# Hybrid trunk on 8 cores: opening, weight casts, passage and end reordered, tile 2's x fetched ahead of weight piece 3

## The diff under test

- SyncE issues the load of tile 2's x ahead of weight piece 3.
- VectorE: tree(0) ahead of cast_alow; norm_h(0) ahead of cast 0, norm_h(1) ahead of cast 1, norm_h(2) ahead of cast 4; setup_waug behind cast 1. Pieces 15, 17, 19 and 21 are cast on ScalarE, between its gates; 20, 22 and 23 move ahead in VectorE's list. setup_ws is two calls, the one for the prompt earlier.
- TensorE: ones_direct(2) ahead of gla_v(1, 0); setup_ws ahead of the gates, setup_wsum ahead of gla_g(0, 1). ScalarE takes norm_rs(2) ahead of gla_v(1, 0). BANKS stays, so the calls that trade places trade banks.
- GpSimd's loads of w_out wait for VectorE's cast of piece 20, for that of piece 19 before.
- Passage: mlp_vs and gla_Sbf(NT - 1) behind mlp_ug(0, 1).
- End: the last half of z on VectorE; ScalarE's root of tile 15 ahead of the squares of tile 16's last half; tile 16's output in quarters, stored in turn from SyncE and ScalarE; tile 15's store in two halves.

```diff
@@ -27,7 +27,7 @@
 WB0 = 13
 WA_ORDER = (2, 3, 4, 5, 0, 1, 6, 7)
 WB_ORDER = (2, 3, 4, 5, 0, 1, 6, 7)
-A_CAST = ("dve", "dve", "act", "dve") + ("dve", "act", "dve", "dve") * 3 + ("dve",) * 8
+A_CAST = ("dve", "dve", "act", "dve") + ("dve", "act", "dve", "dve") * 2 + ("dve", "act") * 5 + ("dve",) * 2
 
 BANKS = "012345670123546071235460721354607215346072154307643062715347015346234720156034721635407243516702317062435170246327056143714563207514326031476520152760"
 
@@ -321,7 +321,7 @@
     vv_pe, bn_dve, lnr_act, vn_dve, wsR_dve, vs_dve = [sem(n) for n in (
         "vv_pe", "bn_dve", "lnr_act", "vn_dve", "wsR_dve", "vs_dve")]
     gg_pe, sg1_act, u_pe, u_dve = [sem(n) for n in ("gg_pe", "sg1_act", "u_pe", "u_dve")]
-    mix_pe, mc_dve, z_pool = sem("mix_pe"), sem("mc_dve"), sem("z_pool")
+    mix_pe, mc_dve, z_pool, z_dve = sem("mix_pe"), sem("mc_dve"), sem("z_pool"), sem("z_dve")
     x2g_pool = sem("x2g_pool")
     y_pe, x2_dve, sqf_act, treef_pool, onesf_pe, rsf_act, yo_dve = [sem(n) for n in (
         "y_pe", "x2_dve", "sqf_act", "treef_pool", "onesf_pe", "rsf_act", "yo_dve")]
@@ -371,7 +371,7 @@
             "u": lambda: (u_dve, 2 * t + j + 1),
             "mix": lambda: (mc_dve, 2 * t + j + 1),
             "y": lambda: (x2_dve, 2 * t + j + 1),
-            "onesf": lambda: (yo_dve, 8 * t + (2 if t == NT - 1 else 8)),
+            "onesf": lambda: (yo_dve, 8 * t + (4 if t == NT - 1 else 8)),
         }[kind]()
 
     def fresh(pe, kind, at):
@@ -685,7 +685,11 @@
             ps = fresh(pe, "y", (t, j))
             if t == 0:
                 weights_B(6 + j)
-            pe.wait_ge(z_pool, 2 * t + 2)
+            if t == NT - 1:
+                pe.wait_ge(z_pool, 2 * t + 1)
+                pe.wait_ge(z_dve, 1)
+            else:
+                pe.wait_ge(z_pool, 2 * t + 2)
             project_T(ps, zT[t % 2], w_out_B[6 + j], 0).then_inc(y_pe, 1)
 
         def ones_f(t):
@@ -706,9 +710,9 @@
         gla_v(0, 0)
         gla_gate_up(0)
         gla_alow(1)
+        ones_direct(2)
         gla_v(1, 0)
         gla_gate_up(1)
-        ones_direct(2)
         gla_alow(2)
         gla_v(2, 0)
         gla_gate_up(2)
@@ -720,14 +724,14 @@
         gla_v(3, 0)
         gla_gate_up(3)
         gla_v(3, 1)
+        setup_ws()
         gla_g(0, 0)
         gla_g(1, 0)
         gla_g(2, 0)
-        setup_ws()
         gla_g(3, 0)
-        gla_g(0, 1)
         setup_wsum(0)
         setup_wsum(1)
+        gla_g(0, 1)
         gla_g(1, 1)
         gla_g(2, 1)
         gla_g(3, 1)
@@ -890,9 +894,10 @@
 
         load_x(0)
         load_x(1)
-        for i in range(4):
+        for i in range(3):
             load_wA(i)
         load_x(2)
+        load_wA(3)
         for i in range(4, 8):
             load_wA(i)
         load_x(3)
@@ -944,16 +949,21 @@
                 sp.wait_ge(vs_dve, 4)
                 sp.dma_start(out=vs_d, in_=vs_buf).then_inc(vs_out, 16)
             if t == NT - 1:
+                for j in (0, 2):
+                    sp.wait_ge(yo_dve, 8 * t + j + 1)
+                    sp.dma_start(out=y_d[t][:, 256 * j:256 * j + 256],
+                                 in_=flat(yo[t % 2])[:, 256 * j:256 * j + 256]).then_inc(y_out[t % 2], 16)
+            elif t == NT - 2:
                 for j in range(2):
-                    sp.wait_ge(yo_dve, 8 * t + j + 1)
+                    sp.wait_ge(yo_dve, 8 * t + 4 * j + 4)
                     sp.dma_start(out=y_d[t][:, half(j)], in_=flat(yo[t % 2])[:, half(j)]).then_inc(y_out[t % 2], 16)
             else:
                 sp.wait_ge(yo_dve, 8 * t + 8)
                 sp.dma_start(out=y_d[t], in_=flat(yo[t % 2])).then_inc(y_out[t % 2], 16)
             if t > 0 and t + NX < NT:
                 load_x1(t + NX)
-        sp.wait_ge(y_out[(NT - 1) % 2], 16 * ((NT + 1) // 2) + 16)
-        sp.wait_ge(y_out[NT % 2], 16 * (NT // 2))
+        sp.wait_ge(y_out[(NT - 1) % 2], 16 * ((NT + 1) // 2) + 48)
+        sp.wait_ge(y_out[NT % 2], 16 * (NT // 2) + 16)
         sp.wait_ge(vs_out, 16)
         sp.wait_ge(stp_out, 16)
         for i in range(NSB):
@@ -1140,8 +1150,8 @@
         norm_sq(2)
         gla_v(0, 0)
         gla_softplus(0)
+        norm_rs(2)
         gla_v(1, 0)
-        norm_rs(2)
         gla_softplus(1)
         cast_A(5)
         gla_v(2, 0)
@@ -1159,11 +1169,15 @@
         gla_enc(1)
         cast_A(13)
         gla_gate(0, 0)
+        cast_A(15)
         gla_gate(1, 0)
         gla_gate(2, 0)
+        cast_A(17)
         gla_gate(3, 0)
         gla_gate(0, 1)
+        cast_A(19)
         gla_gate(1, 1)
+        cast_A(21)
         gla_gate(2, 1)
         gla_gate(3, 1)
         exp_table(1)
@@ -1235,9 +1249,13 @@
                 exp_table(NT - 2)
         mlp_sqf(NT - 2, 1)
         mlp_sqf(NT - 1, 0)
+        mlp_rsf(NT - 2)
         mlp_sqf(NT - 1, 1)
-        mlp_rsf(NT - 2)
         mlp_rsf(NT - 1)
+        for j in (1, 3):
+            act.wait_ge(yo_dve, 8 * (NT - 1) + j + 1)
+            act.dma_start(out=y_d[NT - 1][:, 256 * j:256 * j + 256],
+                          in_=flat(yo[(NT - 1) % 2])[:, 256 * j:256 * j + 256]).then_inc(y_out[(NT - 1) % 2], 16)
 
     @block.vector
     def _(dve):
@@ -1272,10 +1290,12 @@
             dve.wait_ge(cst_in, 16)
             dve.tensor_copy(out=ident_bf[:, :], in_=ident).then_inc(ident_dve, 1)
 
-        def setup_ws():
+        def setup_ws_p():
             dve.wait_ge(ws_in, 16)
             dve.tensor_tensor(out=wsT_p[:, :, :], in0=wsall[:, :, :], in1=mask_p.unsqueeze(1).to_broadcast([128, 4, 128]),
                               op=ALU.mult).then_inc(ws_dve, 1)
+
+        def setup_ws_s():
             dve.wait_ge(ws_pe, 1)
             dve.tensor_tensor(out=wsT_s[:, :, :], in0=banks[bk("ws", 0)][:, 0:512].rearrange("p (a b) -> p a b", a=4),
                               in1=mask_s.unsqueeze(1).to_broadcast([128, 4, 128]), op=ALU.mult).then_inc(ws_dve, 1)
@@ -1519,6 +1539,14 @@
                 dve.tensor_tensor(out=mc[:, 4 * j:4 * j + 4, :], in0=m_ps.rearrange("p (a b) -> p a b", a=4),
                                   in1=C_p[:, 4 * j:4 * j + 4, :], op=ALU.add).then_inc(mc_dve, 1)
 
+        def mlp_z_last():
+            t, j = NT - 1, 1
+            dve.wait_ge(mc_dve, 2 * t + 2)
+            dve.wait_ge(u_dve, 2 * t + 2)
+            dve.wait_ge(y_pe, 2 * t - 2)
+            dve.tensor_tensor(out=zT[t % 2][:, 4 * j:4 * j + 4, :], in0=mc[:, 4 * j:4 * j + 4, :], in1=ug[:, 4 * j:4 * j + 4, :],
+                              op=ALU.mult).then_inc(z_dve, 1)
+
         def mlp_x2(t, j):
             dve.wait_ge(y_pe, 2 * t + j + 1)
             dve.tensor_tensor(out=xB(t)[:, half(j)], in0=xB(t)[:, half(j)], in1=banks[bk("y", (t, j))][:, 0:512],
@@ -1532,9 +1560,9 @@
                 dve.wait_ge(y_out[t % 2], 16 * (t // 2))
             if t == NT - 1:
                 dve.wait_ge(x2g_pool, 2)
-                for j in range(2):
-                    dve.tensor_tensor(out=yo[t % 2][:, 4 * j:4 * j + 4, :], in0=x2g[:, 4 * j:4 * j + 4, :],
-                                      in1=banks[bk("onesf", t)][:, 128:256].unsqueeze(1).to_broadcast([128, 4, 128]),
+                for j in range(4):
+                    dve.tensor_tensor(out=yo[t % 2][:, 2 * j:2 * j + 2, :], in0=x2g[:, 2 * j:2 * j + 2, :],
+                                      in1=banks[bk("onesf", t)][:, 128:256].unsqueeze(1).to_broadcast([128, 2, 128]),
                                       op=ALU.mult).then_inc(yo_dve, 1)
                 return
             for k in range(8):
@@ -1542,19 +1570,19 @@
                                          in1=banks[bk("onesf", t)][:, 128:256], op0=ALU.mult, op1=ALU.mult).then_inc(yo_dve, 1)
 
         setup_vectors()
+        tree(0)
         cast_alow()
-        tree(0)
-        setup_waug()
+        norm_h(0)
         cast_A(0)
-        norm_h(0)
-        cast_A(1)
         gla_alow(0)
         norm_h(1)
+        cast_A(1)
+        setup_waug()
         cast_A(3)
         gla_alow(1)
         gla_scan(0)
+        norm_h(2)
         cast_A(4)
-        norm_h(2)
         gla_scan(1)
         gla_alow(2)
         cast_A(6)
@@ -1568,23 +1596,20 @@
         cast_A(11)
         gla_scan(3)
         setup_ident()
+        setup_ws_p()
         cast_A(12)
-        setup_ws()
         cast_A(14)
-        cast_A(15)
+        setup_ws_s()
         cast_A(16)
+        cast_A(18)
         setup_C(0)
-        cast_A(17)
-        cast_A(18)
+        cast_A(20)
         setup_C(1)
-        cast_A(19)
-        cast_A(20)
+        cast_A(22)
         gla_qe(0)
-        cast_A(21)
+        cast_A(23)
         gla_qe(1)
-        cast_A(22)
         gla_qe(2)
-        cast_A(23)
         gla_qe(3)
         gla_ke(1)
         gla_ke(0)
@@ -1655,14 +1680,14 @@
         mlp_vn(0)
         mlp_wsR(0)
         norm_h(NT + 1)
-        mlp_vs()
-        gla_Sbf(NT - 1)
         gla_x1(NT - 1, 0)
         mlp_ug(0, 0)
         mlp_mc(0, 0)
         mlp_mc(0, 1)
         gla_x1(NT - 1, 1)
         mlp_ug(0, 1)
+        mlp_vs()
```

(5 more changed lines are left out.)

## The program it belongs to

```python
h = rmsnorm(x, norm_g[0])                        # layer 0: gated linear attention
q, k, v, gate, a_low = split(h @ w_in)           # widths 512, 512, 1024, 1024, 16
log_a = log_sigmoid(a_low @ w_a_up + b_a_up) / 16
S_t = diag(exp(log_a_t)) S_{t-1} + k_t^T v_t ; o_t = q_t S_t      # 4 heads, 128 x 256
x = x + (rmsnorm(o, g_onorm) * silu(gate)) @ w_out
h = rmsnorm(x, norm_g[1])                        # layer 1: token-mixing MLP, chunks of 128
u, v, gate = split(h @ w_in2, 3)
v = layernorm(v)                                 # rows of the sample chunk are an output
z = u * (tril(ws) @ v + bs) * silu(gate)         # 4 groups
x = x + z @ w_out2
y = rmsnorm(x, norm_final)
```

## The kernel as it stood

| | us |
|---|---|
| median of 3 runs | 606.16 (605.88 to 607.0) |
| the profiled execution's own time | 607.94 |
| its span (slowest core, 7) | 606.2 |
| spans of the 8 cores | 601.6 to 606.2 |
| PE / VectorE / ScalarE / GpSimd busy | 583.8 / 431.9 / 333.5 / 214.1 |

### Profiler output for the unedited kernel

One profiled execution on the slowest core, in us unless ns is written; L12 is line 12 of the kernel. 1 busy time (PEld: TensorE's weight loads), 2 busy tenths in 40 slices (PEclk: granted clock), 3 DMA queues, 4 the chain that ended last, 5 costly groups with the idle time before them and its releaser, 6 DMA issues.

```text
span 606.2 us, 20162 instructions; the slowest of 8 cores (601.6 to 606.2 us)
## 1 busy us (share of the span) xinstructions
PE 583.8 (96%) x7458; PEld 466.5 (77%) x7458; DVE 431.9 (71%) x967; ACT 333.5 (55%) x675; POOL 214.1 (35%) x240
## 2 busy tenths in 40 slices
PE   5799899999999999999999999999999999999995
PEld 4445878667776677778777878888888888888884
DVE  2576687877777777776558877777777777777764
ACT  3474382986677666774566444444444444444442
POOL 1001520333331233313444134444444544444424
PEclk8799899999999999999999999999999999999999
DMA  8998911557667675752657940022222122222011
GB/s 246 335 263 267 168 41 41 206 165 194 176 165 196 181 204 167 251 155 29 130 127 149 192 149 2 37 71 72 72 71 72 70 71 72 72 72 70 37 72 71
DMA packets 26001, 78.85 MB, mean 130 GB/s; under 512 B 2929, under 2 KB 5105, under 8 KB 25906
## 3 DMA queue, kind: packets, MB, share of 16 engines
q1 hardware_dynamic: 18720, 66.86, 33.6%
q0 software_dynamic: 6784, 10.49, 12.7%
q10 hardware_dynamic: 402, 0.22, 0.2%
HBM read 61.30 MB, written 26.74 MB: 145 GB/s over the span
## 4 chain that ended last, share of the span: by engine, by line
PE 90%; DVE 4%; DMA 2%; issue 2%; ACT 1%; ACTq 0%; POOL 0%; DVEq 0%; POOLq 0%
PE ps L450 49%; PE ps L443 28%; DMA main<-gla_w_a_up 2%; PE ps L617 1%; PE ps L508 1%; PE ps L582 1%; PE ps L592 1%; PE ps L681 1%; PE ps L600 1%; PE ps L585 1%; DVE main L1306 1%; PE ps L624 1%; PE ps L529 1%; PE ps L519 1%; PE ps L561 1%
## 5 line engine op out<-in xcount | busy, mean ns | idle before, releaser
L450 PE MATMUL ps<-main 128*128 128x128 bf16 x5440 | 321.0, 220 | 3.7 <-DVE main L1247 2.3
L450 PEld LDWEIGHTS ps<-main 128*128 128x128 bf16 x5440 | 311.1, 98 | 9.2 <-issue 4.8
L443 PE MATMUL ps<-main 128*128 128x512 bf16 x816 | 190.0, 383 | 1.2 <-DVE main L1247 0.8
L443 PEld LDWEIGHTS ps<-main 128*128 128x128 bf16 x816 | 76.7, 98 | 86.3 <-issue 5.2
L1101 ACT ACT_TABLE_LOAD x16 | 20.5, 1283 | 119.8 <-DVE main L1465 119.8
L1721 POOL TENSOR_TENSOR main<-main 128x1024 bf16<-128x1024 f32 x13 | 30.7, 2365 | 156.3 <-ACT main L1000 156.3
L1748 POOL TENSOR_TENSOR main<-main 128x512 f32<-128x512 f32 x16 | 20.4, 1274 | 104.5 <-ACT main L1117 104.5
L1054 ACT ACTIVATE main<-ps 128x256 bf16<-128x256 f32 x64 | 23.7, 386 | 53.7 <-PE ps L585 53.7
L1743 POOL TENSOR_TENSOR main<-main 128x512 bf16<-128x512 f32 x34 | 43.0, 1267 | 22.3 <-DVE main L1519 12.8
L1711 POOL TENSOR_TENSOR main<-main 128x512 f32<-128x512 f32 x30 | 38.1, 1269 | 21.3 <-ACT main L990 21.2
L1461 DVE BATCH_NORM_STATS2 main<-ps 128x6 f32<-128x512 f32 x34 | 23.7, 698 | 29.9 <-PE ps L443 29.9
(11 more groups left out here) (133 smaller groups left out, 774.2 us busy)
## 6 DMA issues: line engine op xcount, KB each, us to landing
main<-w_gla SPq DMA_DIRECT2D x24, 512.0 KB, 7.9
main<-x SPq DMA_DIRECT2D x17, 512.0 KB, 5.4
main<-st SPq DMA_DIRECT2D x16, 512.0 KB, 5.2
x_kept<-main SPq DMA_DIRECT2D x16, 512.0 KB, 6.0
sts<-main SPq DMA_DIRECT2D x16, 512.0 KB, 6.0
main<-w_cmlp POOLq DMA_DIRECT2D x32, 256.0 KB, 8.1
main<-x_kept SPq DMA_DIRECT2D x16, 512.0 KB, 3.9
y<-main SPq DMA_DIRECT2D x16, 512.0 KB, 2.9
```

The costliest lines, as they stand in the source:

```text
L443: done = pe.matmul(ps[:, 0:512], lhsT=hT[:, kt, :], rhs=w3[:, kt, c0:c0 + 512], start=(kt == 0), stop=(kt == 7))
L450: done = pe.matmul(ps[:, col(r)], lhsT=w3[:, kt, c0 + r * 128:c0 + r * 128 + 128], rhs=hT[:, kt, :], start=(kt == 0), stop=(kt == 7))
```

## Expected

The kernel was taken as bound by PE's matmuls, only PE's waits being movable. Core 6, then last, sums 604.5 - 2.35 - 0.7 - 0.4 + 0.5 = 601.5; set between 603.2 and 601.5, the forecast was 602.3, own range 600.8 to 604.2.

## Timing with the edit

The kernel now needs 0.61% less time.

The changed kernel took 603.75 us, the median of 11 runs (602.81 to 611.97), the kernel before 607.69 beside it, median of 11 (605.88 to 609.63). The ratio is 0.9939 with an interval of 0.9922 to 0.9956; on the 606.16 of the runs shown that is 602.5. It is faster, by 0.6 to 0.8%.

The account below looks back on a forecast made before the run.

Parts of the forecast that it names:

- Key product: PE's wait for piece 23's cast ahead of the key product goes, as ACT takes four casts: -2.35 us.
- Half clock behind the stall: The half-rate spell on core 7 behind the key product's wait goes: -1.6 us there, 0 on core 6.
- ACT's casts: Four more casts on ACT, at most 5.7 us between 42 and 56, fit among its gates: 0.
- w_out's loads: Released near 53, they delay pieces 21 to 23 by 1 to 3 us, set against those pieces' earlier issue: 0.
- The opening: Start up to alow(2): earlier sums, less half clock behind v(0,0); -1.7 on core 7, -0.4 on core 6, -0.4 taken.
- The exchange: Tile 2's x loads ahead of piece 3, delaying piece 3; without it v(0,0) would end up to 1.7 us earlier.
- The passage: mlp_vs and gla_Sbf moved behind ug(0,1) remove PE's wait of 0.7 for POOL's z: -0.7 us, bounds -0.7 and 0.
- The end: Order on ACT shows 0.2, products in quarters cost 0.3, smaller store lands no sooner: together +0.5 us, bounds -0.7 and +1.0.
- z's gain: At the end, y(16,0) starts 0.7 us earlier with z on DVE, but PE waits for tile 15's tree instead: swallowed.
- (a): Rival: the clock stays full behind v(0,0), some 2.1 us less in all, 600.2 us; chance 0.15.
- (b): Rival: the key product still waits, as w_out's loads fall on pieces 21 to 23: 605.3 us; chance 0.12.
- (c): Rival: ACT loads a table at each change between Silu and the casts' Identity, between 42 and 56: 610.1 us; chance 0.05.

Follow-up runs that it names:

- x1_after: The changed kernel, unaltered, measured again beside the kernel before: 603.35 us against 608.67, ratio 0.9919.
- y1: The kernel before with only the change's casts on ACT, setup_ws and setup_wsum order, DVE's cast order and w_out's load condition: 603.16 us against 607.8, 0.9915.
- z1: The changed kernel with the last half of z on POOL again, a single run: 602.14 us.
- x3: The changed kernel with 12 filler matmuls ahead of each of pieces 1, 2 and 3 in v(0,0): 601.89 us, 0.9893 of the kernel before.
- x2: The changed kernel with weight piece 3 again loaded ahead of tile 2's x: 602.04 us, 0.9903 of the kernel before.
- z3: The changed kernel with mlp_vs and gla_Sbf ahead of the x1 and gate products again, a single run: 603.93 us.
- x4: The changed kernel with the squares of tile 16's last half ahead of tile 15's root again: 603.31 us, 0.9924 of the kernel before.
- z2: The changed kernel with tile 16's output in two halves, the second stored from ACT, a single run: 603.28 us.
- after: The changed kernel's first profile, its profiled execution taking 604.82 us.

## Looking back

### Why the prediction was right, and where not

The forecast was 602.3 for 602.5 measured, or 601.2 by x1_after's ratio. By spans it was 601.5 for the last core, and x1_after has 600.9. That the number fits so closely is in part luck. The step from 601.5 to 602.3 took the profiled execution (607.94) for a slow one against a median of 606.16, which is of three runs; the median of eleven is 607.69, so it was an ordinary one. The sum's own 4.7 us are a ratio of 0.992, the forecast's 3.9 one of 0.994, and the two measurements, 0.9939 and 0.9919, do not choose between them. The list of the cores also had a core between the two that I followed, with the same half clock behind the stall:

```profile
core 2: 605.8 us, clock 0.988
```

By the prediction's terms it comes to 605.8 - 2.35 - 1.6 - 0.7 + 0.5 = 601.7 with nothing from the opening, beside core 6's 601.5, so leaving it out did no harm. By its steps:

- **Key product, -2.35.** Right: -2.55 on the cores without a half clock. Piece 23 was cast at 60.1, at the near end of 60 to 61.5. y1 shows that this part alone makes the gain.
- **Half clock behind the stall, -1.6.** Right: 40.6 to 36.43 on three cores (2, 3 and 7), 1.6 of it beyond the stall's share. It came on three of eight cores, behind the stall each time.
- **ACT's casts, 0.** Right, no load of a table, no late bank. **w_out's loads, 0:** right, piece 23's cast took 0.87 beside POOL's loads, which start at 55.8 on core 6 and not near 53.
- **The opening.** The mechanism was right: v(0,0) waits for piece 3, the 1.3 ahead of alow(2) is gone, and the half clock stands behind v(0,0) on 47 of the 48 cores of the six profiles with this opening (core 2 of z1 is without) and costs 1.5 to 2.0 us (x3) for the 2.5 that I took. The exchange was priced right for itself, up to 1.7 us given back: x2 moved gate_up(0) by 1.45, and alow(2) by 0.85 more through the clock, which I had not counted. Two steps failed. The first is that 1.2 to 1.6 us of the early start remain at the end of v(0,0): gate_up(0) starts at 19.86 and 19.98 in the mean for 20.00, as piece 3 lands at 17.9 and 18.0 in the mean for 16.2, so the exchange takes all of it. I had read this on cores 6 and 7 alone, which both had something to lose; of the six others each has alow(2) later in x1_after, by 0.1 to 1.6. The second is "gate_up(2) and piece 7's cast may slip by 0.2: nothing". From alow(2) to gate_up(2) it takes 2.47 (core 3 of x1_after) for 2.01 (core 6 before), 0.34 of it a wait, and from there to alow(3) 6.78 for 6.83. So gate_up(2)'s slip shows in full, as 0.42 on every core, and the longer wait at alow(3) adds nothing. On the core where alow(2) is latest -0.4 was forecast and -0.8 and -0.4 came, less the 0.42; with y1's 27.89 beside them that is no evidence of a gain.
- **The passage, -0.7.** Right: -0.84 (z3).
- **The end, +0.5.** The last store's issue: forecast +0.5, measured +0.56 (14.36 to 14.92). z's gain is swallowed, as forecast (z1: 0). The order on ACT shows with 0.72, not with 0.2 (x4); quarters cost 0.13, not 0.3 (z2). These two alone would give 0.85 with z's nothing; x4's issue is 0.16 ahead of before's, so 0.3 is gained elsewhere. It may be z's, which could come through where the squares and not tile 15's root are last; no run puts z back with the squares first. The term that was mis-sized is "I give a smaller one no less": the last store landed in 1.9 to 2.6 for 2.7 to 3.1, and so the tail is 0.16 shorter in the mean of x1_after (0.05 longer in after), not 0.5 longer.

The misses pull against each other: the last core's span has +0.42 from the opening's slip and -0.7 from the end. The rivals: (a) fell with x1's and the changed kernel's clock in the opening, (b) and (c) with the timelines above. In x3, which makes (a)'s condition true, the run gained 1.5 where (a) had 2.1.

### What to carry to other kernels

Ask of a part of a reordering what the cores that are not last pay for it, and price each slip that a forward move makes behind it: a wait of 1.3 us taken away was worth 0.25 to 0.8, as the work moved forward ran at half clock and DVE fell behind. Where PE waits for its loads in short steps, a few filler matmuls in the waits kept the full rate here, and cost little as long as they end before the load does (12 held v(0,0) up, 7 did less); count them against the shortest wait. And undo parts one by one: here one part made the whole gain, and the best version takes the exchange of the loads and ACT's order at the end back. One profile of eight cores is not enough for the small terms: the mean from gate_up(0) to alow(2) went from 7.04 to 7.57 between profiles in which nothing ahead of it differed.
